# First projections of a decode step from the unnormalised, split input, with the rms factor put into tables and results

**Trace summary.** The page is one execution under the profiler, slowest core; times in us unless marked ns, Lnnn a source line. Parts: engine busy times, 40 slices in busy tenths (PEclk is TensorE's granted clock), DMA queues, the critical chain, the costliest instruction groups (busy, mean ns, idle before and its releaser), DMA issues.

```text
span 1804.4 us, 29595 instructions
## 1 busy us (share of the span) xinstructions
PE 1741.4 (97%) x10989; PEld 1674.8 (93%) x10989; DVE 1081.8 (60%) x1798; ACT 593.9 (33%) x844; POOL 697.1 (39%) x349
## 2 busy tenths in 40 slices
PE   7999999999999899998999999999999999999998
PEld 5868899999999788887999999999999999999998
DVE  5579999998999555556442354444344344344344
ACT  5755642322112577775112231211211211112110
POOL 3405752554886466662122232322322223223220
PEclk9999999999999899999999999999999999999999
DMA  5321112113775323232333131111111111111102
GB/s 192 86 64 36 46 47 84 60 59 130 245 228 182 117 71 88 78 95 83 121 122 121 47 105 36 50 45 46 46 46 47 46 46 46 46 42 51 47 0 99
DMA packets 58513, 146.58 MB, mean 81 GB/s; under 512 B 14602, under 2 KB 14730, under 8 KB 58298
## 3 DMA queue, kind: packets, MB, share of 16 engines
q1 hardware_dynamic: 52642, 125.03, 22.0%
q10 hardware_dynamic: 5072, 16.22, 2.5%
q0 software_dynamic: 720, 4.29, 0.6%
HBM read 125.91 MB, written 19.71 MB: 81 GB/s over the span
## 4 chain that ended last, share of the span: by engine, by line
PE 58%; issue 15%; POOL 10%; DVE 9%; ACT 5%; SPq 2%; DMA 1%; ACTq 0%; DVEq 0%; POOLq 0%
PE PS L534 16%; PE PX L962 13%; PE PS L914 9%; PE PS L869 5%; POOL WLO L1459 4%; PE PS L822 3%; PE PS L792 2%; DVE S L1803 2%; POOL DLO L1625 2%; POOL TG L1621 2%; DVE M L1801 2%; PE PX L805 2%; PE PS L850 2%; DVE LD L1783 2%; PE PS L637 1%
## 5 line engine op out<-in xcount | busy, mean ns | idle before, releaser
L1459 POOL TENSOR_TENSOR WLO<-WRAW,WHI 128x1024 fp32r<-128x1024 f32 x102 | 256.6, 2515 | 527.7 <-ACT WHI L1004 527.5
L914 PE MATMUL PS<-X2H,WHI 128*128 128x344 f32 (+1 forms) x1032 | 330.4, 320 | 0.3 <-POOL WLO L1459 0.3
L914 PE MATMUL PS<-X2L,WHI 128*128 128x344 f32 (+1 forms) x1032 | 330.4, 320 | 0.0
L914 PE MATMUL PS<-X2H,WLO 128*128 128x344 f32 (+1 forms) x1032 | 330.0, 320 | 0.0
L534 PE MATMUL PS<-XH,WHI 128*128 128x346 f32 (+1 forms) x984 | 321.2, 326 | 6.0 <-POOL WLO L1459 4.8
L534 PE MATMUL PS<-XL,WHI 128*128 128x346 f32 (+1 forms) x984 | 317.9, 323 | 0.0
L534 PE MATMUL PS<-XH,WLO 128*128 128x346 f32 (+1 forms) x984 | 317.2, 322 | 0.0
L1803 DVE MATCH_REPLACE8 S<-M,S 128x1024 f32<-128x1024 f32 (+3 forms) x224 | 206.0, 926 | 0.0
L534 PEld LDWEIGHTS PS<-XH,WHI 128*128 128x128 f32 x984 | 186.3, 189 | 15.9 <-issue 9.2
L1801 DVE MAX8 M<-S 128x8 f32<-128x1024 f32 (+3 forms) x224 | 200.8, 932 | 0.4
L2005 DVE TENSOR_TENSOR HX<-HX,PX 128x344 f32<-128x344 f32 x264 | 135.3, 513 | 108.3 <-PE PX L962 108.3
(11 more groups left out here) (282 smaller groups left out, 3163.7 us busy)
## 6 DMA issues: line engine op xcount, KB each, us to landing
WRAW<-wtiles SPq DMA_DIRECT2D x93, 512.0 KB, 3.6
KR<-cache_k SPq DMA_DIRECT2D x64, 256.0 KB, 3.0
RING<-cache_v SPq DMA_DIRECT2D x64, 256.0 KB, 2.9
DRAW<-wdown SPq DMA_DIRECT2D x11, 1024.0 KB, 4.9
gates<-EV ACTq DMA_DIRECT2D x13, 519.0 KB, 3.8
WRAW<-wtiles ACTq DMA_DIRECT2D x10, 512.0 KB, 5.7
XT<-xT SPq DMA_DIRECT2D x8, 528.0 KB, 7.7
SGA<-gates SPq DMA_DIRECT2D x8, 519.0 KB, 3.5
```

The source lines that it names most:

```text
L914: last = nc.tensor.matmul(PS[b][:, c, 0:n], w[b][:, kk, :], x[:, kk, t0 + c * n:t0 + (c + 1) * n], start=(kk == 0 and p == 0), stop=(kk == ...
L1459: nc.gpsimd.tensor_tensor(WLO[b][:, :, :], WRAW[b][:, :, :], WHI[b][:, :, :].bitcast(F32), ALU.subtract).then_inc(w_lo[b], 1)
```

**Old kernel.**

| what | value |
|---|---|
| time, median of 3 runs (lowest to highest) | 1806.97 us (1803.0 to 1807.43) |
| the profiled execution: time, span | 1806.21 us, 1804.4 us |
| busy, share of the span: TensorE, VectorE, ScalarE, GpSimd | 97%, 60%, 33%, 39% |
| TensorE busy in 80 to 100, 100 to 120, 160 to 180 us | 16.85, 17.70, 20.00 us |
| one operation on 128x1056: ScalarE copy, VectorE input times factor, GpSimd subtraction beside an idle VectorE | 1.08, 1.30, 2.5 us |
| high part, low part of a weight tile (ScalarE, GpSimd) | 1.04, 2.35 us |

**Reference program.**

```python
xf = x.astype(jnp.float32)
xn = xf * lax.rsqrt(jnp.mean(xf * xf, axis=-1, keepdims=True) + EPS) * attn_norm_w
q, k, v, qi, ki, wi, cx, cb, cc, ga, gc = jnp.split(xn @ w_in, split_at, axis=-1)
...
qi = rope(qi.reshape(B, T, IDX_HEADS, IDX_DIM), pos)
ki = rope(ki[:, :, None, :], pos)[:, :, 0]
...
s = jnp.einsum('bqhd,bsd->bqhs', qi, ki)
sc = jnp.einsum('bqhs,bqh->bqs', jax.nn.relu(s), wi) * IDX_SCALE
_, sel = lax.top_k(sc, topk)
```

**Patch.** Tiles 0 to 4 are projected from x times attn_norm_w, split into XH and XL directly as x arrives; ScalarE also squares x. The rms factor is then spread by TensorE and copied into an SBUF tile RMS; it multiplies the tables COS and SIN, the gates' results and the head weights WI. While the scores run, x is loaded a second time into three buffers XR; VectorE multiplies it by the norm weight and RMS, ScalarE rounds it to XH and GpSimd makes XL, for tiles 5 and later. The load of tile 1 moves ahead of x's last five k tiles, those of tiles 6 and 7 ahead of the second load of the rope tables. The copy to SELR moves behind the projections of k and q. What is left out of the diff are buffer addresses, counts of semaphores and removed lines that have no new counterpart.

```diff
         ps_y = [t[:, :, 0:YW] for t in PS]
 
         EARLY = (ACC, ROT2[1])
+        SQUARES = (ACC, EV[0], EV[1], ROT[0], ROT[1], ROT2[0], ROT2[1], SIN2)
+        RENORM = 2
 
...
@@ -351,10 +354,11 @@
             sp.dma_start(WV[:, :], io["smallw"]).then_inc(wv_in, 16)
             load(0, 0)
             for k in range(KD):
+                if k == 3:
+                    load(1, 1)
                 if k == 5:
                     sp.dma_start(CK[:, :], io["consts"]).then_inc(const_in, 16)
                 sp.dma_start(XT[:, k, :], xt_d[:, k, :]).then_inc(x_in[k], 16)
-            load(1, 1)
             sp.dma_start(COS[:, :], io["cos"]).then_inc(rope_in, 16)
             sp.dma_start(SIN[:, :], io["sin"]).then_inc(rope_in, 16)
             sp.wait_ge(pt_in, 16)
@@ -380,8 +384,12 @@
             load(5, 1)
             for s in range(5, NS):
                 indexer_pages(s)
-            sp.wait_ge(wi_t, 1)
-            sp.wait_ge(i_out, 1)
+            sp.wait_ge(w_lo[0], 3)
+            load(6, 0)
+            sp.wait_ge(w_lo[1], 3)
+            load(7, 1)
+            sp.wait_ge(n_t, KD)
+            sp.wait_ge(n_lop, KD)
             sp.dma_start(COS2[:, :], io["cos"]).then_inc(rope_in, 16)
             sp.dma_start(SIN2[:, :], io["sin"]).then_inc(rope_in, 16)
...
-            def raw_proj(k0, k1):
-
-                pe.wait_ge(w_lo[0], 1)
-                for kk in range(k0, k1):
-                    pe.wait_ge(x_in[kk], 16)
-                    for c in range(NCH):
-                        last = nc.tensor.matmul(PS[1][:, c, 0:CH], W0[:, kk, :], XT[:, kk, c * CH:(c + 1) * CH],
-                                                start=(kk == 0), stop=(kk == KD - 1))
-                if k1 == KD:
-                    last.then_inc(mm[0], 1)
...
+            def norm_sums():
+
+                pe.wait_ge(const_in, 16)
+                pe.wait_ge(n_acc, 4)
                 for t in range(NB):
...
                 last.then_inc(n_sum, 1)
-                pe.wait_ge(n_rc, 2 * (r + 1))
+
+            def spread_norm():
+
+                pe.wait_ge(n_rc, 2)
+                pe.wait_ge(ps_free[1], 1)
                 for t in range(NB):
                     w = min(P, TP - t * P)
-                    last = nc.tensor.matmul(dst[:, t // 4, (t % 4) * P:(t % 4) * P + w],
-                                            RT[0:w, t:t + 1].to_broadcast([w, P]), CK[0:w, C_ID:C_ID + w], start=True, stop=True)
+                    dst = PX[t // 4][:, (t % 4) * P:(t % 4) * P + w] if t < 8 else PS[1][:, 2, 0:w]
+                    last = nc.tensor.matmul(dst, RT[0:w, t:t + 1].to_broadcast([w, P]), CK[0:w, C_ID:C_ID + w],
+                                            start=True, stop=True)
                 last.then_inc(n_bc, 1)
 
...
-            raw_proj(0, 6)
-            pe.wait_ge(const_in, 16)
-            norm_sums(ACC, 0, PS[0])
-            raw_proj(6, KD)
-
-            pe.wait_ge(ki_raw, 1)
-            first_proj(1, 0, 0)
+            pe.wait_ge(w_lo[0], 1)
+            for kk in range(KD):
+                pe.wait_ge(n_lo, kk + 1)
+                for c in range(NCH):
+                    for p, (w, x) in enumerate(((WHI, XH), (WHI, XL), (WLO, XH))):
+                        last = nc.tensor.matmul(PS[0][:, c, 0:CH], w[0][:, kk, :], x[:, kk, c * CH:(c + 1) * CH],
+                                                start=(kk == 0 and p == 0), stop=(kk == KD - 1 and p == 2))
+            last.then_inc(mm[0], 1)
+            proj(1, 0, XH, XL, mid1=norm_sums)
 
             def head_weights():
 
...
-            proj(0, 1, XH, XL, head_weights)
+            proj(0, 1, XH, XL, spread_norm)
...
-            proj(1, 1, XH, XL, t0=C0, n=CW)
+            proj(1, 1, XH, XL, head_weights, extra=lambda: pe.wait_ge(n_bc, 3), t0=C0, n=CW)
             proj(0, 2, XH, XL, t0=C0, n=CW)
...
-            proj(1, 2, XH, XL, turn_weights, mid1=weigh_past)
+            proj(1, 2, XH, XL, turn_weights, extra=lambda: pe.wait_ge(n_lop, KD), mid1=weigh_past)
...
-            def norm_rest(tmp, r):
-                act.wait_ge(n_sum, r + 1)
-                nc.scalar.activation(RT[:, 0:8], PX[0][:, 0:8], ACT.Sqrt, bias=eps, scale=1.0 / D).then_inc(n_rt, 1)
-                nc.scalar.activation(RT[0:32, 8:9], PX[0][0:32, 8:9], ACT.Sqrt, bias=eps[0:32, :], scale=1.0 / D).then_inc(n_rt, 1)
-                for k in range(KD):
-                    act.wait_ge(n_t, KD * r + k + 1)
-                    nc.scalar.copy(XH[:, k, :], tmp[k % 4][:, :]).then_inc(n_hi, 1)
-                    if k == 2:
-                        act.wait_ge(mm[0], 1)
...
-            act.sem_inc(w_hi[0], 1)
-            for k in range(KD):
+            def split_x(k):
+
                 act.wait_ge(x_in[k], 16)
-                norm_squares(XT, k, EV, ACC, 0)
+                nc.scalar.activation(XH[:, k, :], XT[:, k, :], ACT.Copy, scale=WV[:, W_AN + k:W_AN + k + 1]).then_inc(n_hi, 1)
+
+            def square_x(k):
+
+                nc.scalar.activation(SQUARES[k][:, :], XT[:, k, :], ACT.Square).then_inc(n_sq, 1)
+
+            hi(0, 0)
+            act.wait_ge(wv_in, 16)
+            split_x(0)
+            split_x(1)
+            square_x(0)
+            split_x(2)
+            square_x(1)
+            split_x(3)
+            square_x(2)
+            split_x(4)
+            split_x(5)
+            square_x(3)
             hi(1, 0)
-            act.wait_ge(const_in, 16)
-            norm_rest(ROT + EV, 0)
+            split_x(6)
+            split_x(7)
+            for k in range(4, KD):
+                square_x(k)
 
             def early_gate(b, k):
 
-                act.wait_ge(mm[b], k + 1)
                 dst = EARLY[1 - b]
-                nc.scalar.activation(v3(dst[:, C0:T]), ps_c[b], ACT.Sigmoid).then_inc(ps_free[b], 1)
                 act.wait_ge(ps_free[b], k + 1)
+                step(nc.scalar.activation(dst[:, C0:T], dst[:, C0:T], ACT.Sigmoid))
                 act.dma_start(gates_d[1 - b, :, C0:T], dst[:, C0:T]).then_inc(g_dma[b], 16)
...
@@ -1058,16 +1051,24 @@
                                        EV[b][e * HD:(e + 1) * HD, TPR:TPR + NS]).then_inc(qz_c, 1)
 
 
+            act.wait_ge(mm[0], 1)
+            nc.scalar.copy(v3(KIE[:, :]), ps_all[0]).then_inc(ps_free[0], 1)
             hi(0, 1)
             act.wait_ge(ps_free[0], 1)
-            act.wait_ge(n_lop, 4)
+            act.wait_ge(n_accp, 3)
             swap(ROT[0], KIE, i_rot)
+            act.wait_ge(const_in, 16)
+            act.wait_ge(n_sum, 1)
+            nc.scalar.activation(RT[:, 0:8], PX[0][:, 0:8], ACT.Sqrt, bias=eps, scale=1.0 / D).then_inc(n_rt, 1)
+            nc.scalar.activation(RT[0:32, 8:9], PX[0][0:32, 8:9], ACT.Sqrt, bias=eps[0:32, :], scale=1.0 / D).then_inc(n_rt, 1)
             act.wait_ge(mm[1], 1)
-            act.wait_ge(n_lo, 4)
             nc.scalar.copy(v3(EV[1][:, :]), ps_all[1]).then_inc(ps_free[1], 1)
             act.wait_ge(ps_free[1], 1)
             hi(1, 1)
             swap(ROT[1], EV[1], i_rot)
+            act.wait_ge(n_bc, 1)
+            nc.scalar.copy(RMS[:, 0:1024].rearrange("p (h t) -> p h t", h=2), PXX[:, :, :]).then_inc(n_bc, 1)
+            nc.scalar.copy(RMS[:, 1024:TP], PS[1][:, 2, 0:32]).then_inc(n_bc, 1)
             act.wait_ge(i_out, 1)
             nc.scalar.copy(KH2[0:HD, :], KIO[:, :]).then_inc(i_hi, 1)
             nc.scalar.copy(KH2[HD:P, :], KIO[:, :]).then_inc(i_hi, 1)
...
@@ -1086,9 +1087,25 @@
             early_gate(1, 1)
             hi(1, 2)
             query_heads(1, 0)
+            act.wait_ge(n_acc, 4)
+            for k in range(3):
+                act.dma_start(XR[k][:, :], xt_d[:, k, :]).then_inc(x_in[k], 16)
             act.wait_ge(i_lo, 6)
-
             early_gate(0, 2)
+
+            def load_again(k):
+
+                if k >= 3:
+                    act.wait_ge(n_lop, k - 2)
+                act.dma_start(XR[k % 3][:, :], xt_d[:, k, :]).then_inc(x_in[k], 16)
+
+            def renorm_high(k):
+
+                act.wait_ge(n_t, k + 1)
+                nc.scalar.copy(XH[:, k, :], XR[k % 3][:, :]).then_inc(n_hi, 1)
+                if 3 <= k + 2 < KD:
+                    load_again(k + 2)
+
             for u in range(4 * (NB - 2)):
                 b = 2 + u // 4
                 act.wait_ge(sc_mm, u + 1)
...
@@ -1102,7 +1119,10 @@
                     if s >= 2:
                         act.wait_ge(di_mm, s - 1)
                     nc.scalar.copy(KIP[s % 2][:, :, :].rearrange("p q t -> p (q t)"), PX[s % 2][:, :]).then_inc(kip_c, 1)
+                if u % 3 == 0 and u // 3 in range(1, KD + 1):
+                    renorm_high(u // 3 - 1)
                 if u == 3 * NS - 1:
+                    act.wait_ge(n_lop, 6)
                     act.wait_ge(di_mm, NS)
                     for par in range(2):
                         ins = nc.scalar.activation(RD[:, :].rearrange("p (q r t) -> p r q t", r=2, t=P)[:, par, :, :],
...
@@ -1144,10 +1164,8 @@
             act.wait_ge(sc_acc, 4 * (NB - 2))
```

(147 more changed lines are left out.)

**Estimate beforehand.** Up to 126 us a chain through several engines bounds the kernel, then TensorE is nearly full. Front +3, scores stage +6, copy -1 sum to +8 us: 1815 us, 8 times in 10 between 1802 and 1826.

**After the run.** The edit cost 1.6% of the run time.

The changed kernel takes 1835.66 us (median of 4; 1832.45 to 1836.67). Its ratio to the kernel before is 1.0161, 95% interval 1.0142 to 1.018: slower by about 29 us (with one run more than in the first table the kernel before takes 1806.81 us). The profiled execution has a span of 1834.0 us against 1804.4 us.

What follows compares the result with a forecast made beforehand.

Steps and rivals of the forecast that it cites:

- SyncE's page loop fixes the loads of weight tiles 2 and 3, and the rms factor is ready at about 54.7 us: Front: 16 key pages issued in 22.83 us, so tile 3 lands at 48.2 us; ScalarE work then delays the factor's copy.
- From the factor to the keys 2.5 + 2.5 + 1.3 us: Front: GpSimd scales SIN, rotates the keys, VectorE adds; keys end at about 61 us, before at 57.4 us.
- Of the front's delay 3 us were to be kept when the scores start: Start of the scores, 85.2 us before: 3 us of the keys' later end is kept there.
- The scores stage would grow by 6 us: Scores stage: new work on VectorE, ScalarE and GpSimd fills the slack and more; +6 us.
- A ScalarE copy less behind the scores saves 1 us: Behind the scores: a ScalarE copy of 1 us leaves the path; -1 us.
- A later end of the scores passes to the end: From 126 us TensorE is nearly full, so a shift of the scores' end passes to the kernel's end.
- The rival named: Gaps in the scores stage hold the new work, front makes up 10 us ahead of the keys: 1797 us; faster 0.20.

**Why the direction was right and the size wrong.**

The forecast was slower by 8 us, 1815 us with a range of 1802 to 1826 us; measured were 1835.66 us. The main cause is the renormalising put between the scores: it made that stage 19.6 us longer (59.9 us instead of 40.3 us). With VectorE's multiplication, ScalarE's copy and GpSimd's subtraction all cut to 32 columns the stage took 40.2 us again and the kernel 1814.86 us. The remaining 10 us arise ahead of the scores, where rope now waits for the rms factor; with that wait and the scaling of the tables taken out the scores started 11.3 us earlier and the kernel took 1821.09 us.

- **SyncE's page loop fixes the loads of weight tiles 2 and 3, and the rms factor is ready at about 54.7 us: right.** The factor was copied by 56.3 us, 1.6 us later. SyncE's timeline after the change shows the loop still in front of tile 2, 1.4 us later than before:

```profile
10.57 22.94 SPq L369 DMA_DIRECT2D KIDX<-cache_kidx  x16
33.72 0.35 SPq L351 DMA_DIRECT2D WRAW<-wtiles  x1
```

- **From the factor to the keys 2.5 + 2.5 + 1.3 us: wrong, it took 10.6 us.** The sum used the time of each operation beside an idle partner. Here one semaphore starts VectorE and GpSimd together, and they hold each other up in turn (timeline after):

```profile
56.40 3.54 POOL L1502 TENSOR_TENSOR SIN<-SIN,RMS 128x1056 f32<-128x1056 f32 x1 [3.17 <-ACT RMS L1071]
...
57.65 3.40 DVE L1722 TENSOR_TENSOR KIE<-KIE,COS 64x1056 f32<-64x1056 f32 x1
...
63.47 3.43 DVE L1725 TENSOR_TENSOR KIO<-KIE,ROT 64x1056 f32<-64x1056 f32 x1 [2.42 <-POOL ROT L1506]
```

  GpSimd's multiplication waits until VectorE's COS x RMS (56.36 to 57.62 us) is done, VectorE's next one until GpSimd's is done, and the final addition, behind the rotated keys, until GpSimd's next rotation is done. Alone these three take 2.5, 1.26 and 1.26 us.

- **Of the front's delay 3 us were to be kept when the scores start: wrong, 10.4 us were.** The keys themselves ended 9.5 us later, and behind them nothing was won back: from the keys to the first relu it took 28.4 us before and 29.3 us after.

- **The scores stage would grow by 6 us: the step that failed by most, it grew by 19.6 us.** The 6 us were an addition without a working. Two readings failed. First, the added work was set against the idle time of the whole stage (25.6 us busy of 40.9 us). But the new work lies in one serial round: VectorE's multiplication, ScalarE's copy, the relu behind it, VectorE's weighing. A gap elsewhere does not hold it. Cutting the multiplication alone took 9.0 us off the stage though VectorE had 13 us of idle time there; cutting the copy alone took 4.1 us off it. Second, a VectorE operation of 1.25 us that took 2.39 us beside GpSimd was seen but given no price of its own. It had waited for GpSimd's operation to end: it started at 31.51 us and ended at 33.90 us, 1.11 us behind this subtraction (timeline before):

```profile
30.33 2.46 POOL L1468 TENSOR_TENSOR XL<-ROT,XH 128x1056 fp32r<-128x1056 f32 x1 [8.10 <-ACT XH L1019]
```

  In the changed kernel ScalarE's copy releases GpSimd's subtraction just ahead of the relu that VectorE needs, so each of the eight subtractions of about 2.46 us meets a VectorE operation that starts behind it and waits out its rest. That is 1.3 to 1.8 us each time, 12 us in sum; VectorE was busy 47.5 us in the stage, and 35.4 us when the subtraction was short. With that cut alone the stage lost 10.9 us and the kernel took 1824.58 us. About 2 us of the growth (an estimate from four and six matmuls on the chain) came with TensorE's granted clock, which stood at 0.50 from 144 to 150 us; with all three operations short the same matmuls took 1.07 and 1.30 us instead of 1.89 and 2.30 us.

  The Trainium skill, SBUF — State Buffer, section "Who interferes with whom", says that a VectorE instruction with two inputs in SBUF contends with a GpSimd instruction that reads SBUF. It calls the port pair that the two share an exclusive lock. This trace agrees: the VectorE operation with the inputs EV and S that started at 108.17 us, 0.5 us behind a GpSimd subtraction, ended at 110.66 us, 0.55 us after the subtraction, where alone it takes 0.75 us. At half speed it would have ended at 109.7 us, ahead of the subtraction.

- **A ScalarE copy less behind the scores saves 1 us: right, but it was lost again.** From the first to the second projection behind the scores it took 16.0 us before and 14.9 us with all three operations short, and 16.5 us in the changed kernel. There TensorE had waited for 2.5 us when the projection began at 156.11 us (1.2 us before the change). The granted clock was 1.00 at first and then, from about 157.5 to 160.9 us, 0.50, the level of 1.2 GHz, so the projection's first 24 matmuls took 5.65 us instead of 4.10 us.

- **A later end of the scores passes to the end: right.** The next projection began 30.0 us later, the span ended 29.6 us later.

The rival named, that the gaps hold the new work and the front makes up 10 us, failed in both parts: even with the wait for the factor and the scaling of the tables taken out, the scores started only 0.9 us earlier than before the change. ScalarE then still split the keys behind its copy of the factor, as the program orders it, at 55.75 us, though they were summed at 47.4 us.

**What to carry to other kernels.**

Before work is moved into the idle time of a stage, find the round that sets the stage's pace and ask whether the new operations stand in it in series; if they do, their durations count (here 9.0 of 10.6 us of multiplications and 4.1 of 8.6 us of copies), however idle each engine is on average. A VectorE operation with two inputs in SBUF that starts behind a GpSimd subtraction costs the rest of that subtraction, so look at which semaphore starts the two: a copy that releases both at once makes them collide every time. A factor that is to be applied late is only worth having late if its own path (sums, spread, copy, scaling of tables) ends before its first user; here that user stood directly behind it.

**What the runs showed of the hardware.**

- Additions, multiplications and subtractions on SBUF of VectorE and of GpSimd held each other up, in both directions. A VectorE multiplication by a scalar (TENSOR_SCALAR) of 128x512 took 2.23 us behind a subtraction on GpSimd and 0.48 us where the subtraction was cut short, and GpSimd's 128x1056 multiplication took 3.54 us when it started 0.04 us behind a VectorE operation of 1.26 us, otherwise about 2.46 us. Not every VectorE operation is held up: a step of the top-k (MATCH_REPLACE8, 128x1024) took 1.21 us in the midst of a GpSimd subtraction, and 1.21 us beside an idle GpSimd. Timeline after:

```profile
101.57 2.48 POOL L1513 TENSOR_TENSOR XL<-XR,XH 128x1056 fp32r<-128x1056 f32 x1 [10.59 <-ACT XH L1105]
...
102.10 2.23 DVE L1762 TENSOR_SCALAR S<-EV,WI 128x512 f32<-128x512 f32 x1 [0.85 <-ACT EV L1115]
...
164.28 1.21 DVE L1836 MATCH_REPLACE8 S<-M,S 128x1024 f32<-128x1024 f32 x1
...
170.17 2.38 POOL L1479 TENSOR_TENSOR WLO<-WRAW,WHI 128x1024 fp32r<-128x1024 f32 x1 [16.35 <-ACT WHI L997]
...
170.70 1.21 DVE L1836 MATCH_REPLACE8 S<-M,S 128x1024 f32<-128x1024 f32 x1
```

- TensorE's granted clock in the scores stage was 0.96 before and 0.86 after the change, in which it was busy 42.6 of 60.5 us instead of 36.8 of 40.9 us. At the end of the stage after the change it stood at 0.50 (1.2 GHz) from 144 to 150 us, behind a wait of 2.15 us, at 1.00 (2.4 GHz) from 151 to 157 us, at 0.50 again from 158 to 160 us, about 1.4 us after a wait of 2.55 us had ended, and at 1.00 from 161 us on.
